# Gate matmuls of the first two layers: chunks 1 to 3 with 512 moving columns for the high weights, in two PSUM banks

## The diff under test

Chunks 1 to 3 of the gate go through `wide_chunk` into two banks each. ACT copies both right halves to gu and counts the new semaphore g_part; DVE adds the left halves to that, waits for the sum (`link`) and multiplies by the row norm as before. Chunk 0 stays as it is. The waits of PE for free banks are moved accordingly.

```diff
-GATE_BANKS = (7, 0, 1, 7)
+GATE_BANKS = ((7,), (0, 1), (7, 2), (0, 1))
...
+        def gate_half(i, part):
+
+            b0, b1 = GATE_BANKS[i]
+            return ps[:, b0:b1 + 1 if b1 > b0 else b1 - 1:b1 - b0, part * S:(part + 1) * S]
...
                 for i in range(4):
+                    if i:
+                        ac.wait_ge(w_used, START[gate] + i + 1)
+                        nc.scalar.copy(gu[:, i % RING, :, :], gate_half(i, 1)).then_inc(g_part, 1)
                     if i == 3 and layer:
                         split(last(gate) + RING)
                     ac.wait_ge(g_raw, 4 * layer + i + 1)
...
                 for i in range(4):
-                    ve.wait_ge(w_used, START[gate] + i + 1)
-                    src = bank(GATE_BANKS[i]).rearrange("p (f t) -> p f t", f=2)
-                    nc.vector.tensor_tensor(gu[:, i % RING, :, :], src, over2(rst[:]), ALU.mult
-                                            ).then_inc(g_raw, 1)
+                    g = gu[:, i % RING, :, :]
+                    if i:
+                        ve.wait_ge(g_part, 3 * layer + i)
+                        link(nc.vector.tensor_tensor(g, gate_half(i, 0), g, ALU.add))
+                    else:
+                        ve.wait_ge(w_used, START[gate] + 1)
+                    src = g if i else bank(GATE_BANKS[0][0]).rearrange("p (f t) -> p f t", f=2)
+                    nc.vector.tensor_tensor(g, src, over2(rst[:]), ALU.mult).then_inc(g_raw, 1)
...
-                                    if name == "v1" and (i, kk, n, t) == (0, 0, 1, 1):
-                                        pe.wait_ge(g_raw, 4)
+                                    if name == "v1" and (i, kk, n, t) == (0, 0, 0, 0):
+                                        pe.wait_ge(g_raw, 3)
...
                 for i in range(4):
+                    if i == 0:
+                        f_chunk(GATE_BANKS[0][0], START[gate], ple, True)
+                        spread_r(ple)
+                        continue
                     if i == 1:
                         pe.wait_ge(h_ok, 4 * NORM[ple])
+                    if i == 2:
+                        pe.wait_ge(h_ok, 4 * NORM[ple] + 1)
                     if i == 3:
-                        pe.wait_ge(g_raw, 4 * layer + 1)
-                    f_chunk(GATE_BANKS[i], START[gate] + i, ple, i == 0)
-                    if i == 0:
-                        spread_r(ple)
+                        pe.wait_ge(g_raw, 4 * layer + 2)
+                    wide_chunk(GATE_BANKS[i], START[gate] + i, xs[XBUF[ple]], KT)
+            pe.wait_ge(g_raw, 7)
             f_pair(EV_BANKS[0:2], START["ev"], "mix2")
```

More of the change, by code:

```diff
@@ L276, in mixer_kernel @@
         hid_lo = sem("hid_lo")
+        g_part = sem("g_part")
         g_raw = sem("g_raw")
```

## The computation

```python
for i in range(DEPTH):                                 # DEPTH = 2
    ...                                                # attention, swiglu
    gate = jax.nn.sigmoid(rmsnorm(h, norm_ple[i]) @ ple_w_gate[i])   # 256x1024 @ 1024x1024
    h = h + gate * (p[i] @ ple_w_proj[i])
...                                                    # next layer: rmsnorm(h, ...) @ w
```

## Where the time went without the edit

| what | value |
|---|---|
| time, median of 3 runs | 1220.89 us |
| the profiled execution: its time, its span | 1220.78 us, 1219.0 us |
| granted TensorE clock, mean | 0.999 |
| PE busy | 1211.2 us (99%), 7616 matmuls |
| DVE, ACT busy | 967.7 us (79%), 699.8 us (57%) |
| chain that ended last | PE 96%, DVE 2%, ACT 1%, issue 1% |
| ACT copy gu<-ps 128x512 (feed-forward, L890) | 585 ns mean |
| DVE add gu<-ps,gu 128x512 (feed-forward, L1535) | 691 ns mean |
| gate of layer 0, gate of layer 1 | about 312 to 335 us, 636 to 660 us |

### Its profile

How to read it: one execution, slowest core, us unless ns; L and a number is a source line. 1 busy time by engine, 2 the same in 40 slices (tenths; PEclk the granted TensorE clock), 3 DMA queues, 4 the chain that set the end, 5 groups by cost and what they waited for, 6 DMA issues and landing times.

```text
span 1219.0 us, 20249 instructions
## 1 busy us (share of the span) xinstructions
PE 1211.2 (99%) x7616; PEld 1081.9 (89%) x7616; DVE 967.7 (79%) x1317; ACT 699.8 (57%) x1029; POOL 69.0 (6%) x88
## 2 busy tenths in 40 slices
PE   9999999999999999999999999999999999999998
PEld 7999888888988898888899998888888889888886
DVE  7897887766788878777567988999767897899943
ACT  7576655544566765555446446666445766666642
POOL 0010000041000000000000100000300100000000
PEclk9999999999999999999999999999999999999999
DMA  8634697756464457765555667776564744777551
GB/s 304 206 107 138 177 251 207 215 188 200 156 197 152 139 150 205 205 181 182 188 187 169 221 178 205 197 201 197 174 209 152 225 131 118 219 201 198 186 192 50
DMA packets 277554, 224.22 MB, mean 184 GB/s; under 512 B 8320, under 2 KB 264592, under 8 KB 277232
## 3 DMA queue, kind: packets, MB, share of 16 engines
q1 hardware_dynamic: 275200, 214.44, 58.1%
q0 software_dynamic: 1712, 8.30, 1.9%
q10 hardware_dynamic: 576, 0.57, 0.1%
HBM read 222.22 MB, written 1.06 MB: 183 GB/s over the span
## 4 chain that ended last, share of the span: by engine, by line
PE 96%; DVE 2%; ACT 1%; issue 1%; DMA 0%; ACTq 0%; POOLq 0%; POOL 0%; DVEq 0%
PE ps L1932 36%; PE ps L1938 19%; PE ps L1809 6%; PE ps L1810 6%; PE ps L1811 6%; PE ps L1905 4%; PE ps L1910 2%; PE ps L2182 2%; PE ps L2060 2%; PE ps L2062 2%; PE ps L2061 2%; PE ps L2146 2%; PE ps L2147 2%; PE ps L2148 2%; PE ps L2201 2%; PE ps L2235 1%
## 5 line engine op out<-in xcount | busy, mean ns | idle before, releaser
L1053 DVE TENSOR_TENSOR wlo<-raw,whi 128x2048 fp32r<-128x2048 f32 x187 | 422.7, 2262 | 100.0 <-ACT whi L661 99.7
L661 ACT CAST whi<-raw 128x2048 fp32r<-128x2048 f32 (+1 forms) x203 | 382.0, 1883 | 132.8 <-PE ps L1811 48.1
L1932 PE MATMUL ps<-x,whi 128*128 128x512 f32 x1408 | 337.1, 391 | 0.0
L1932 PEld LDWEIGHTS ps<-x,whi 128*128 128x128 f32 x1408 | 258.0, 188 | 49.2
L1809 PE MATMUL ps<-x,whi 128*128 128x256 f32 x680 | 196.6, 289 | 0.2 <-DVE wlo L1053 0.2
L1810 PE MATMUL ps<-x,whi 128*128 128x256 f32 x680 | 192.2, 283 | 0.0
L1811 PE MATMUL ps<-x,wlo 128*128 128x256 f32 x680 | 192.2, 283 | 0.0
L1938 PEld LDWEIGHTS ps<-x,wlo 128*128 128x128 f32 x1408 | 180.8, 191 | 7.4
L1938 PE MATMUL ps<-x,wlo 128*128 128x256 f32 x1408 | 183.2, 283 | 0.0
L1809 PEld LDWEIGHTS ps<-x,whi 128*128 128x128 f32 x680 | 129.7, 191 | 2.7 <-issue 1.1
L1810 PEld LDWEIGHTS ps<-x,whi 128*128 128x128 f32 x680 | 129.8, 191 | 0.3
(11 more groups left out here) (201 smaller groups left out, 1478.5 us busy)
## 6 DMA issues: line engine op xcount, KB each, us to landing
raw<-in_ffn_w_in SPq DMA_DIRECT2D x88, 512.0 KB, 5.0
raw<-in_ffn_w_gate SPq DMA_DIRECT2D x44, 512.0 KB, 4.0
raw<-in_ffn_w_up SPq DMA_DIRECT2D x44, 512.0 KB, 5.3
raw<-in_ffn_w_out SPq DMA_DIRECT2D x38, 512.0 KB, 4.3
raw<-in_ffn_w_down SPq DMA_DIRECT2D x32, 512.0 KB, 4.2
raw<-in_na_w_qkv SPq DMA_DIRECT2D x24, 512.0 KB, 4.6
raw<-in_od_w_in SPq DMA_DIRECT2D x24, 512.0 KB, 4.7
raw<-in_da_w_qkv SPq DMA_DIRECT2D x22, 512.0 KB, 5.8
```

The source lines that it names most:

```text
L661: nc.scalar.copy(whi[:, c % RING, 0:n], raw[:, c % RING, 0:n]).then_inc(w_hi, 1)
L1053: nc.vector.tensor_tensor(wlo[:, c % RING, 0:n], raw[:, c % RING, 0:n], whi[:, c % RING, 0:n].bitcast(F32), ALU.subtract).then_inc(w_lo, 1)
L1932: return mm(bank(banks[f]), hi[:, k, cols[f]], x[:, k, :, :].rearrange("p a t -> p (a t)"), start=first, stop=end, skip_group_check=opened ...
```

## Measured

The kernel now needs 1.1% more time.

The kernel after takes 1233.89 us (median of 5 runs, 1233.59 to 1235.67) against 1221.01 us for the kernel before in the same comparison: 12.9 us or 1.1% slower, ratio 1.0111 with a 95% interval of 1.0100 to 1.0122. The profiled execution has a span of 1232.3 us, 13.3 us longer than before.

What follows compares the result with a forecast made beforehand. The prediction took a loop between ACT and DVE to bound both gates: 6 us lost in layer 1 plus 5 in layer 0 make 11 us, PE gain included. It gave 1232 us, 8 in 10 between 1226.5 and 1237.

Steps and rivals of the forecast that it cites:

- The loop sets the pace: Gates: the ACT-DVE loop takes about 7.7 us a turn in layer 1, where PE needs 5.6; 8.6 to 9.2 in layer 0.
- In layer 1 the split of the second chunk of layer 2's input product ends 6.3 us later: Layer 1: the split of chunk ev1 ends near 669.1 us instead of 662.8, which makes PE 6 us later.
- In layer 0 the value product starts 4 us later and waits 1 us more for its second chunk: Layer 0: third update of h starts near 338.4 us, before 334.36; second chunk's split costs about 1 us more: 5 us.
- The wide matmuls give 1.1 us: Both gates, PE: each tile takes 0.348 instead of 0.36 us, saving 0.19 us a chunk, 1.1 us for six.
- Little is given back later: Behind both gates: little of the delay comes back, as PE is busy behind both places.

## Afterwards

### Why the prediction was right, and where it was off

The main cause of the 12.9 us is a loop between ScalarE and VectorE that the change closes. VectorE used to scale a gate chunk straight from PSUM. Now it needs ScalarE's copy of the right halves, and in ScalarE's program that copy stands behind the next layer's x and squares of the previous pair of tiles. Those need VectorE's update of h, which comes behind VectorE's weight split. The number that shows it: with only the copy moved ahead of the x and the squares, the kernel takes 1225.8 us, 5.6 us above before instead of 12.9. Of the 12.9 us about 2.4 are matmuls at the lower clock behind one of the new waits.

- **The loop sets the pace, 7.7 us a chunk in layer 1 where TensorE needs 5.6.** Right: measured copy to copy, 7.71 us. In layer 0, where 8.6 to 9.2 us were forecast, the turns are 8.24 and 8.95 us. With the copy put in the path of the old kernel, without any wide matmul or additional sum, the turn in layer 1 was 6.99 us and the kernel 9.4 us slower.
- **In layer 1 the split of the second chunk of layer 2's input product ends 6.3 us later, and TensorE with it.** The split ends 6.35 us later, so the count of the loop was right. TensorE, though, lost 8.8 us there, not the predicted 6. The step that was mis-sized is the price of a wait: it was set equal to its length. The two waits there, 1.9 and 4.6 us, are 6.5 us, near the forecast; the matmuls behind them had no term. Behind the 4.6 us wait the granted clock was at its lower level (1.2 GHz), and some 25 matmuls took 0.21 us each instead of 0.12. With idle matmuls (their result is never read) put into the waits, and VectorE as late as ever, this stretch was 2.4 us shorter.
- **In layer 0 the value product starts 4 us later and waits 1 us more for its second chunk: 5 us.** The sum is right, 5.0 us. The first term is 3.6 us (TensorE's wait is 4.1 us, since it ends the gate about 0.5 us earlier); the second is not there: no wait for the second chunk appears. After the 4.1 us wait for h the first 7 matmuls of 512 columns took 0.43 us each instead of 0.23, 1.3 us in all, and the second chunk's weights were ready by then. When the clock was held up by idle matmuls, the wait for the second chunk did appear (0.57 us), and only 0.5 us was won. That the sum came out right is therefore luck: slow matmuls that had no term filled the time in which the forecast saw a wait.
- **The wide matmuls give 1.1 us.** TensorE's own gain is as forecast. From the first matmul of gate chunk 1 in layer 0 to the end of chunk 3 it takes 16.94 us (317.35 to 334.29) where it took 17.51 (317.71 to 335.22): 0.57 us less, the half of 1.1. But the next product doesn't start by it: it waits 4.1 us for h right behind. Even with the copy moved, the wide kernel was 1.4 us slower than the narrow one with an equal additional operation on VectorE (1225.8 and 1224.4 us), since the first copy delays VectorE by 1.3 us in layer 1.
- **Little is given back later.** Right: from the norm sum of layer 2 to the end the kernel takes 543.75 us, 543.9 before.
- **What the prediction didn't separate: VectorE's own added sum.** An additional operation of that size on VectorE alone, in the old kernel, cost 4.2 us: three turns of 0.72 us make 2.2 in layer 1, another 1.5 are again the lower clock after a wait of 2.4 us, and the rest is layer 0. This cost and that of the loop don't simply add up: the sum is one of the pieces of the loop's turn (6.99 us without it, 7.71 with it). VectorE and TensorE were nearly level in layer 1 before (5.6 and 5.8 us a chunk), so any addition to VectorE there shows in the time.

The predicted 1232 us (1226.5 to 1237) holds the measured 1233.9. The 1.9 us between them are mainly the lower clock in layer 1 (2.4 us), which had no term; what is left is small differences both ways, the traced run's 0.5 us among them (13.3 us longer by its span, 12.9 by the medians). The Trainium skill tells of the same in "TensorE: Matmul & The Clock Gate", section "HAM oscillation — how this bites in real kernels": an engine left waiting for its next data between bursts of matmuls is throttled, and the next burst starts cold. This case's trace agrees, with 0.43 against 0.23 us and 0.21 against 0.12 us for the matmuls behind its two long waits.

### What to carry to other kernels

Before an operation moves from one in-order engine to another, find what stands ahead of it there and follow that back: if it needs a later product of the engine that is being relieved, the two engines take turns, and the sum of the turn, not the busy share of either (here 79% and 57%), sets the pace. The place in the program then matters more than the operation: six copies of 0.56 us behind the squares cost 9.4 us. And a new wait of several microseconds on TensorE should be priced at its length plus the slower matmuls behind it, unless another wait follows that hides them.

### What the runs showed of the hardware

In these traces the matmuls behind TensorE's waits of 2.3, 2.4, 3.2, 3.8, 4.1 and 4.6 us ran in part at the lower clock and took 0.09 us (256 columns) or 0.2 us (512 columns) longer each; those behind the waits of 1.5 us and 1.9 us did not. The clock fell at different points: in the wait of 4.6 us it was 0.79 in 672 to 673 us and 0.50 in 673 to 674, while TensorE still stood; behind the wait of 3.2 us (copy moved ahead) about ten matmuls ran at 0.12 us first, and only then it was 0.83 in 667 to 668 us and 0.50 in the three us that follow. The same wait need not always bring the same price: of five runs of the kernel with one more VectorE operation, one had a mean clock of 1.000 and was 1.7 us shorter than the other four. Nor does the mean clock of a run give the price: the changed kernel's runs at 0.994 took 1233.59 to 1233.89 us, those at 0.996 took 1234.15 and 1235.67 us; why is not shown.

Idle matmuls into an unread bank kept the granted clock at 1.00 through the same stretches, though they brought less than the slow matmuls had cost: 2.9 us of 3.6 in the two stretches, and 1.8 us in the times.
